# Attention scores of a hybrid encoder layer: eight 64 by 32 matmuls a step in place of two of 64 by 128

**Profiler page.** One profiled execution on the slowest core, in us unless ns is written; L12 is line 12 of the kernel. 1 busy time (PEld: TensorE's weight loads), 2 busy tenths in 40 slices (PEclk: granted clock), 3 DMA queues, 4 the chain that ended last, 5 costly groups with the idle time before them and its releaser, 6 DMA issues.

```text
span 1866.9 us, 38171 instructions; the slowest of 8 cores (1843.6 to 1866.9 us)
## 1 busy us (share of the span) xinstructions
PE 1706.5 (91%) x15314; PEld 706.0 (38%) x15314; DVE 959.0 (51%) x1237; ACT 1091.7 (58%) x1368; POOL 270.7 (15%) x295
## 2 busy tenths in 40 slices
PE   5999877856798989889999899999999999999998
PEld 2444322311233333333333334444444444444443
DVE  2555565765637476362263632576754565444231
ACT  3777997999677987987779767463221131131110
POOL 2223334452001112110011100130000000000000
PEclk9999978878899999999999999999999999999999
DMA  9786797998655455463443653577896675755622
GB/s 183 207 224 197 158 163 139 153 153 168 179 150 125 130 138 179 141 180 108 127 136 117 170 153 104 163 216 224 238 297 184 191 237 154 224 168 166 185 75 84
DMA packets 168809, 312.19 MB, mean 167 GB/s; under 512 B 32704, under 2 KB 45248, under 8 KB 168640
## 3 DMA queue, kind: packets, MB, share of 16 engines
q1 hardware_dynamic: 130832, 248.22, 47.3%
q0 software_dynamic: 37808, 61.54, 15.8%
HBM read 282.64 MB, written 70.12 MB: 189 GB/s over the span
## 4 chain that ended last, share of the span: by engine, by line
PE 69%; ACT 11%; DMA 10%; issue 4%; DVE 4%; SPq 1%; POOL 0%; POOLq 0%; DVEq 0%; ACTq 0%
PE ps_all L991 33%; PE ps_all L993 16%; PE ps_all L1022 7%; PE ps_all L1050 5%; ACT arena L1171 5%; PE ps_all L1066 4%; DMA arena<-gl_d 2%; DMA arena<-xT 2%; DMA arena<-rs_d 2%; PE ps_all L1072 2%; DMA lr_d<-arena 1%; ACT arena L1183 1%; DMA gl_d<-arena 1%; ACT L1171 1%; ACT L1195 1%
## 5 line engine op out<-in xcount | busy, mean ns | idle before, releaser
L991 PE MATMUL ps_all<-arena 128*128 128x512 bf16 x3050 | 661.1, 379 | 1.4 <-ACT arena L1124 0.7
L1171 ACT ACTIVATE arena<-ps_all 128x1024 bf16<-128x1024 f32 x512 | 499.1, 1030 | 98.9 <-PE ps_all L1050 97.1
L991 PEld LDWEIGHTS ps_all<-arena 128*128 128x128 bf16 x3050 | 298.0, 98 | 361.3 <-issue 2.7
L993 PE MATMUL ps_all<-arena 128*32 128x512 bf16 x6744 | 401.0, 384 | 12.4 <-DVE arena L1382 9.3
L1223 ACT ACTIVATE arena<-ps_all 128x512 f32<-128x512 f32 x176 | 105.4, 599 | 402.0 <-PE ps_all L991 346.8
L993 PEld LDWEIGHTS ps_all<-arena 128*32 128x32 bf16 x6744 | 181.9, 98 | 202.1 <-issue 29.3
L1382 DVE SCALAR_TENSOR_TENSOR arena<-arena,ps_all 128x512 f32<-128x512 f32 x176 | 120.5, 685 | 253.2 <-ACT arena L1223 253.0
L1050 PE MATMUL ps_all<-arena 64*128 64x512 bf16 x1024 | 172.8, 399 | 81.6 <-ACT arena L1171 80.6
L1022 PE MATMUL ps_all<-arena 128*128 128x512 bf16 x832 | 204.9, 394 | 10.9 <-DVE arena L1271 4.6
L1389 DVE SCALAR_TENSOR_TENSOR arena<-arena,ps_all 128x512 bf16<-128x512 f32 x176 | 120.7, 687 | 113.4 <-PE ps_all L993 76.8
L1066 PE MATMUL ps_all<-arena 128*32 128x512 bf16 x2048 | 165.6, 402 | 7.3 <-DVE arena L1279 6.7
(11 more groups left out here) (73 smaller groups left out, 1349.9 us busy)
## 6 DMA issues: line engine op xcount, KB each, us to landing
arena<-wg_s SPq DMA_DIRECT2D x176, 256.0 KB, 2.8
arena<-wu_s SPq DMA_DIRECT2D x176, 256.0 KB, 2.7
arena<-wd_s SPq DMA_DIRECT2D x128, 352.0 KB, 3.6
arena<-xT SPq DMA_DIRECT2D x64, 512.0 KB, 8.4
arena<-wo_s SPq DMA_DIRECT2D x64, 256.0 KB, 3.9
outT<-arena POOLq DMA_DIRECT2D x64, 256.0 KB, 3.3
xl_d<-arena POOLq DMA_DIRECT2D x32, 256.0 KB, 5.4
gl_d<-arena POOLq DMA_DIRECT2D x32, 256.0 KB, 7.8
```

Of the source, the lines that this page charges most:

```text
L991: return mm(out, lhsT=w, rhs=rhs, start=start, stop=stop)
L993: ins = mm(out[32 * f:32 * f + 32, :], lhsT=w[:, 32 * f:32 * f + 32], rhs=rhs, start=start, stop=stop)
L1171: q.at(act(out=Pb[i % NPB], in_=bank(pair(i)[0], 1024), func=AF.Exp, scale=0.125)).then_inc(exped, 1)
```

**Timings so far.**

- time, median of 3 runs: 1868.43 us (1867.15 to 1868.86)
- the profiled execution: its time, its span: 1868.69 us, 1866.9 us
- spans of the 8 cores: 1843.6 to 1866.9 us
- TensorE (PE) busy: 1706.5 us, 91%
- ScalarE (ACT) busy: 1091.7 us, 58%
- VectorE (DVE) busy: 959.0 us, 51%
- GpSimd (POOL) busy: 270.7 us, 15%
- chain that ended last, by engine: PE 69%, ACT 11%, DMA 10%, issue 4%, DVE 4%
- mean granted clock of TensorE, slowest core: 0.966

**Reference program.**

```python
D_MODEL, BATCH, SEQ = 1024, 16, 2048
HEAD_DIM, N_Q_HEADS, N_KV_HEADS, Q_BLOCK = 64, 8, 2, 128
D_FF = 2816

def block_attention(q, k, v):
    # q (B,S,Hq,D), k/v (B,S,Hkv,D); bidirectional GQA swept over 128-query blocks
    ...
    scale = HEAD_DIM ** -0.5

    def one_block(qblk):           # (B, KV, G, Qb, D)
        s = jnp.einsum('bkgqd,bksd->bkgqs', qblk, kt,
                       preferred_element_type=jnp.float32) * scale
        p = jax.nn.softmax(s, axis=-1).astype(vt.dtype)
        return jnp.einsum('bkgqs,bksd->bkgqd', p, vt)
    ...

def reference(x, ...):
        u = rms_norm(h, norm_mix[l])
        proj = jnp.einsum('bsd,de->bse', u, w_in[l])
        q, k, v, xl, gl = jnp.split(proj, splits, axis=-1)
        q = apply_axial_rope(rms_norm(q, q_norm[l]), cos, sin)
        k = apply_axial_rope(rms_norm(k, k_norm[l]), cos, sin)
        attn_out = block_attention(q, k, v)
        ...                        # the recurrence gives lru_out
        mixed = jnp.concatenate([rms_norm(attn_out, out_norm_attn[l]),
                                 rms_norm(lru_out, out_norm_lru[l])], axis=-1)
        h = h + jnp.einsum('bse,ed->bsd', mixed, w_out[l])
        u = rms_norm(h, norm_ffn[l])
        ff = jax.nn.silu(jnp.einsum('bsd,df->bsf', u, w_gate[l])) * jnp.einsum('bsd,df->bsf', u, w_up[l])
        h = h + jnp.einsum('bsf,fd->bsd', ff, w_down[l])
```

**Modification.** Each score step wrote two matmuls, one for each kv head, with 64 rows and 128 columns of weights (the keys). Now each of them is four matmuls of 64 rows and 32 keys, each into its own 32 partitions of the same bank. The products, the banks, the order of the plan and all waits stay as they were.

```diff
@@ -1047,8 +1047,10 @@
                         kc = i % 16
                         for u in range(2):
                             rows = slice(64 * u, 64 * u + 64)
-                            ins = mm(bank(pair(i)[0] + u), lhsT=kT[s][rows, kc * 128:kc * 128 + 128],
-                                     rhs=qb[n % 2][rows, :], start=True, stop=True)
+                            for f in range(4):
+                                keys = kc * 128 + 32 * f
+                                ins = mm(bank(pair(i)[0] + u)[32 * f:32 * f + 32, :], lhsT=kT[s][rows, keys:keys + 32],
+                                         rhs=qb[n % 2][rows, :], start=True, stop=True)
                         ins.then_inc(scored, 1)
```

**Outcome.** Change in run time: +0.35%.

The changed kernel took 1876.33 us (median of 11 runs) against 1869.23 us for the kernel before (11 runs). The ratio is 1.0035, 95% interval 1.0021 to 1.0048: slower by 6.5 us (0.0035 x 1869), between 4 and 9. Some executions of either kernel, in which the cores of one die show a lower granted clock, took up to 2126 us: the medians include them, the ratios do not. Timed once more for the experiments, the ratio was 1.0039 (1.0024 to 1.0054). The profiled execution took 1878.13 us with a span of 1876.6 us.

What follows compares the result with a forecast made beforehand. TensorE was taken to set the pace from 480 us on, busy 662 of 710 us. No gain from shape or streaming, plus 8 us of later starts, two thirds on the path, summed to 5 us more: 1873 us, between 1845 and 1896.

Steps and rivals of the forecast that it cites:

- Step 1: Around each score issue: changing from 128 by 32 tiles to 64 by 32 and back still costs about 0.11 us each way.
- Step 2: Within a score step: eight tiles of 64 by 32 stream together like two of 64 by 128, 0.216 us, no gain.
- the bad case: Double issues: second step's weights no longer load behind the first step's matmuls, another 0.1 us each, 20 us in all.
- Step 3: End of each score issue: six more matmuls start some 25 ns later, 313 issues 8 us, about two thirds on the path.
- the other side: Late stretch: cost is of columns alone, most changes of shape vanish, about 44 us, giving 1825 us; chance of faster 0.2.
- 66 us of changes of shape: All 313 score issues, 114 single and 199 double: changes of shape into and out of scores cost some 66 us.

**Why the prediction was right: both changes of shape stayed, and six more starts were added to each issue.**

The prediction had four steps: (1) changing from 128 by 32 tiles to 64 by 32 ones and back still costs about 0.11 us each way, so nothing is won; (2) eight small tiles stream as fast as two large ones, 0.216 us a step; (3) six more matmuls start one after the other and put the end of each of the 313 issues off by 25 ns, two thirds of it on the path, 5 us; (4) 1873 us, slower. Measured were 1876.33 us (1869.23 for the kernel before, in the same runs) and a ratio of 1.0035 (1.0021 to 1.0048), 1.0039 (1.0024 to 1.0054) when timed again.

**The main cause of the outcome.** The gain that small tiles could have brought did not arise, and each issue of scores got 19 to 20 ns longer; this is shown for somewhat over half of the 6.5 us. Double issues in front of narrow matmuls went from 536 to 555 ns, single ones from 320 to 340. In the trace of the changed kernel the last matmul of the second step starts 250 ns after the first of the issue, in the kernel before 230, and the next group starts 306 ns after that last start in both. So the next shape follows the last start at a fixed distance, and in these forms whatever makes that start late is paid in full. With four instead of eight matmuls of 64 by 32 a step the last start came at 236 ns and the issue lasted 542 ns: 3.3 ns for each matmul. From the 114th step, the last single issue, to the last score, three profiles of kernels with eight small matmuls in all later steps had 696.8, 694.6 and 698.4 us in the mean of the cores, three with two matmuls 693.2, 693.5 and 692.5: 3.5 us more, as much as 199 double issues of 18 ns.

**Step 1 held.** In the changed kernel the two gaps around the scores are still there, 309 ns from the last narrow matmul's start to the first score and 306 from the last score's start to the next group. Scores made with the same 128 by 32 tile as their neighbours (an experiment that leaves half of them out) had 194 ns in both places, so a change of shape costs 0.11 us, as the prediction had it. Rows alone differ between 64 by 32 and 128 by 32, and that was enough, as the kernel before already showed between 64 by 128 and 128 by 128 (0.33 us). The Trainium skill, page "TensorEngine Tiling (Array Packing)", section "Key Properties", says that changing the tiling mode, and not merely the tile, drains TensorE; these traces agree, with about 0.11 us for each change.

**Step 2 held.** The second step started 226 ns after the first in both forms, and the weights of the second step still loaded behind the first step's matmuls; the extra 0.1 us a double issue that was feared for the bad case did not come.

**Step 3 had the mechanism; that its 5 us came so near is in part luck.** It put 25 ns on an issue, from an estimate of 4 ns a matmul (the row that it read shows only that four start within 20 ns), and 20 were measured, less 2 to 3 ns won on the way in. That two thirds lie on the path was not worked out from anything. The double issues' share, 3.5 us, arrived whole. The single issues can add at most 2.3 us, and such an amount is lost in the scatter: from the first score to the 114th step the profiles of kernels with two matmuls there took 331.9 to 338.8 us, those of the changed kernel 337.4 and 336.3. The Trainium skill, page "TensorE: Matmul & The Clock Gate", section "Part 3: Packing small matmuls — row/col tiling", states about 4 ns of issue for each concurrent tile; the trace has 3.3 ns.

**What lies ahead of the first score.** Another 2 to 3 us had no term in the prediction. The first scores come at 152.4 and 151.5 us in two profiles of the changed kernel, at 148.3, 150.1 and 150.5 where TensorE's program is the one before, and the difference is there within 40 us. The ScalarE instruction that starts at 38.0 us in the first profile starts at 38.0, 39.2 and 39.5 us in the three profiles with TensorE's old program, at 39.8 to 40.5 in the four with 384 or 1024 matmuls more, and at 40.7 to 41.2 in the four with 2388 or 3072 more (means of the cores), though all have the same instructions up to there. That a kernel with a longer program on TensorE gets off later is thus what eleven profiles suggest. It is not shown as a cause, no run made this program longer without touching the scores, and the packets that bring instructions do not explain it: in ten of the eleven profiles none starts in these 40 us.

**What stays open.** Two kernels were slower than their issues explain: four matmuls of 64 by 32 a step (7 ns an issue, 2 us expected) measured 1.0037 (1.0017 to 1.0057), and the new form from the double issues on (4 us expected) 1.0049 (1.0023 to 1.0074). In their profiles the excess was there by the 114th step, in the second although all instructions up to there were the old ones. Small alterations do not do it: the new form in the last 64 steps alone, 384 matmuls more, measured 1.0006 (0.9993 to 1.0019), and 512 empty instructions in ScalarE's program 1.0009 (0.9994 to 1.0023); a kernel compared with itself gave 1.0011 (1.0000 to 1.0022). The time of the 114th step also scatters, from 482 to 490 us over five profiles of kernels that run the same instructions up to there. Beside the first 40 us the differences arise between 266 and 294 us, where the chain of waits of the kernel before shows 35 us of one DMA (the gate rows coming back, from 253 us on). So of the 6.5 us, 3.5 are shown as the cost of double issues, 2 to 3 lie ahead of the first score with their cause open, and the interval of 4 to 9 us leaves room for a little more.

**The price of the other side was too high.** Had the changes of shape vanished, 44 us were to vanish with them. The kernel whose scores had their neighbours' shape really lost them, 0.222 us a double issue, but only about 170 of the 199 double issues lie between narrow matmuls on both sides, so that some 40 us were there to win. It gained about 22 us (ratio 0.9884, 0.9854 to 0.9914), 26 us between the 114th step and the last score. Idle time on TensorE took the place of the rest: in the cores with complete records 53 us between 480 and 1190 us against 44. About 4 us of it is the wait on exponentials ahead of scores (31 us in place of 27, mean of the cores from 488 us on); the others are not told apart. (The prediction's 66 us of changes of shape over all 313 issues are 69 by its own 0.11 us each; nothing hangs on that.)

**What to carry to other kernels.**

Before small matmuls are cut into tiles with as many columns as their neighbours', compare the whole tile, rows too: 64 by 32 beside 128 by 32 was still another shape, and each change of shape cost 0.11 us here, 0.222 us for the two around an issue. Where the shape changes, use as few matmuls as fill the array, since each further one put the end off by 3.3 ns; where it stays, four more matmuls a step cost next to nothing from issue to issue (437 against 432 ns for a double issue), though the whole kernel took 6 us more in four executions each, which stays unexplained. And where a stretch mixes TensorE's pace with waits, take only part of what its instructions would save: here 26 us of 40. When a difference is as small as 0.3%, look also at the part of the trace that the edit cannot have touched: here 2 to 3 of 6.5 us stood there before the first score.

**What the runs showed of the hardware that was not expected.**

With four tiles of 64 by 64 a step the issue lasted as long (555 to 556 ns) as with eight of 64 by 32: the count saved 14 ns, but the second step began 14 ns later, 240 ns after the first in place of 226, and a single issue lasted 340 ns where four tiles of 64 by 32 took 326. A first step behind a change of shape thus depends on the width of the weight tile, and 64 columns took longer than 32 and longer than 128. The records of the weight loads have the same 14 ns (duration in ns, least, median and most; the kernel before, four matmuls of 64 by 32, four of 64 by 64):

```profile
L1050 PEld LDWEIGHTS ps_all<-arena x1024: 92/93/115, 150.9 to 1186.9; 64*128 64x128 bf16 x171
L1052 PEld LDWEIGHTS ps_all<-arena x2048: 88/89/112, 151.1 to 1184.8; 64*32 64x32 bf16 x187
L1052 PEld LDWEIGHTS ps_all<-arena x2048: 102/103/152, 152.2 to 1187.3; 64*64 64x64 bf16 x187
```

A load of 64 columns took 103 ns, one of 32 columns 89, and one of 128 columns only 93. The Trainium skill's page "TensorEngine Tiling (Array Packing)", section "Restrictions" under "Tile-to-Partition Mapping", says that column tiling turns Fast Weight Load off. By that, tiles of 32 and 64 columns are loaded in the plain way and tiles of 128 columns need not be; the order of the three loads fits. Why the load shows behind a change of shape, and only there, no run isolates, so that part is a reading and not shown. In single issues of 64 by 64 tiles the next narrow group also came 330 ns after the last start, where the other forms of 64 rows have 316: the last start alone does not set the end there.
